# Per-group RMSNorm statistics, and the sum of squares moved beside the residual adds

## What was changed

The statistics of a norm are computed and used by group of four tiles: the squares and 1/rms of group g+1 stand in the program ahead of the scaling and transposing of group g. For the second and the third norm the squares are no longer in the norm. They are emitted right behind the residual adds of each tile, in the output projection and in the last MLP block; their elementwise result, which nobody reads, goes to the start of `hT`.

```diff
@@ -317,33 +317,43 @@
             def rows(t):
                 return 128 if t < NT else NS
 
-            def norm_to_hT(j, o_tmp):
+            def norm_sq(t, junk_ap, junk_names):
+                r = rows(t)
+                S.op('act', lambda e, t=t, r=r: e.activation(out=junk_ap[0:r, :], in_=x_sb[0:r, t, :], func=AF.Square,
+                                                             accum_out=ss[0:r, t:t + 1]),
+                     reads=[('x', t)], writes=list(junk_names) + [('ss', t)])
+
+            def norm_to_hT(j, o_tmp, presq=False):
                 S.region = 'norm'
                 junk = A.bf16(o_tmp, [D])
                 xn = [A.bf16(o_tmp + 512 + i * 2048, [4, D]) for i in range(2)]
-                for t in range(17):
-                    r = rows(t)
-                    S.op('act', lambda e, t=t, r=r: e.activation(out=junk[0:r, :], in_=x_sb[0:r, t, :], func=AF.Square,
-                                                                 accum_out=ss[0:r, t:t + 1]),
-                         reads=[('x', t)], writes=['junk', ('ss', t)])
-                S.op('dve', lambda e: e.tensor_scalar(out=rs1[:, 0:17], in0=ss[:, 0:17], scalar1=1.0 / D, scalar2=EPS,
-                                                      op0=ALU.mult, op1=ALU.add),
-                     reads=[('ss', t) for t in range(17)], writes=['rs1'])
-                S.op('pool', lambda e: e.tensor_tensor(out=rstd[:, 0:17], in0=rs1[:, 0:17], in1=mhalf[:, 0:17], op=ALU.pow),
-                     reads=['rs1', 'mhalf'], writes=['rstd'])
-                for g in range(5):
+                groups = [list(range(4 * g, 4 * g + 4)) for g in range(4)] + [[16]]
+
+                def stage_sq(g):
+                    tiles = groups[g]
+                    if not presq:
+                        for t in tiles:
+                            norm_sq(t, junk, ['junk'])
+                    c0, c1 = tiles[0], tiles[-1] + 1
+                    S.op('dve', lambda e: e.tensor_scalar(out=rs1[:, c0:c1], in0=ss[:, c0:c1], scalar1=1.0 / D, scalar2=EPS,
+                                                          op0=ALU.mult, op1=ALU.add),
+                         reads=[('ss', t) for t in tiles], writes=[('rs1', g)])
+                    S.op('pool', lambda e: e.tensor_tensor(out=rstd[:, c0:c1], in0=rs1[:, c0:c1], in1=mhalf[:, c0:c1], op=ALU.pow),
+                         reads=[('rs1', g), 'mhalf'], writes=[('rstd', g)])
+
+                def stage_main(g):
                     buf = xn[g % 2]
-                    tiles = list(range(4 * g, 4 * g + 4)) if g < 4 else [16]
+                    tiles = groups[g]
                     for i, t in enumerate(tiles):
                         r = rows(t)
                         if (t % 2) == 0:
                             S.op('act', lambda e, t=t, r=r, i=i, buf=buf: e.activation(
                                 out=buf[0:r, i, :], in_=x_sb[0:r, t, :], func=AF.Copy, scale=rstd[0:r, t:t + 1]),
-                                reads=[('x', t), 'rstd'], writes=[('xn', g % 2, i)])
+                                reads=[('x', t), ('rstd', g)], writes=[('xn', g % 2, i)])
                         else:
                             S.op('dve', lambda e, t=t, r=r, i=i, buf=buf: e.tensor_scalar(
                                 out=buf[0:r, i, :], in0=x_sb[0:r, t, :], scalar1=rstd[0:r, t:t + 1], scalar2=None,
-                                op0=ALU.mult), reads=[('x', t), 'rstd'], writes=[('xn', g % 2, i)])
+                                op0=ALU.mult), reads=[('x', t), ('rstd', g)], writes=[('xn', g % 2, i)])
                     if g < 4:
                         for kc in range(8):
                             b = bank()
@@ -376,6 +386,12 @@
                             S.op('dve', lambda e, b=b, kc=kc: e.tensor_scalar(
                                 out=hT[:, kc, SEQ:TC], in0=Pb(b)[:, kc * 16:(kc + 1) * 16], scalar1=gcol[:, j, kc:kc + 1],
                                 scalar2=None, op0=ALU.mult), reads=[PSR(b), ('gcol', j)], writes=[('hT', kc, 4)])
+
+                stage_sq(0)
+                for g in range(5):
+                    if g + 1 < 5:
+                        stage_sq(g + 1)
+                    stage_main(g)
 
             def hT_reads(kcs=range(8), gs=range(5)):
                 return [('hT', kc, g) for kc in kcs for g in gs]
@@ -861,6 +877,7 @@
                     S.op('dve', lambda e, b=b, t=t, r=r, nb=nb: e.tensor_tensor(out=x_sb[0:r, t, nb * 512:(nb + 1) * 512],
                                                                                 in0=x_sb[0:r, t, nb * 512:(nb + 1) * 512], in1=Pf(b)[0:r, :], op=ALU.add),
                          reads=[PSR(b), ('x', t)], writes=[('x', t)])
+                norm_sq(t, hT[:, 0, 0:1024], [('hT', 0, 0), ('hT', 0, 1)])
 
             def sample_head(h):
                 hb = h % 2
@@ -1010,7 +1027,7 @@
                 S.op('pool', lambda e, fb=fb, i2=i2: e.dma_start(out=wd[i2], in_=wd_v[:, fb * 4:(fb + 1) * 4, :]),
                      reads=['phaseB_ok'], writes=[('wd', i2)] + extra, dma=True)
                 if fb == 0:
-                    norm_to_hT(1, o_nt)
+                    norm_to_hT(1, o_nt, presq=True)
                     S.region = 'B'
                 if fb == 1:
                     pre_gen = prefetch_c()
@@ -1042,6 +1059,10 @@
                         S.op('dve', lambda e, b=b, t=t, r=r, nb=nb: e.tensor_tensor(out=x_sb[0:r, t, nb * 512:(nb + 1) * 512],
                                                                                     in0=x_sb[0:r, t, nb * 512:(nb + 1) * 512], in1=Pf(b)[0:r, :], op=ALU.add),
                              reads=[PSR(b), ('x', t)], writes=[('x', t)])
+                    if fb == NFB - 1:
+                        S.region = 'norm'
+                        norm_sq(t, hT[:, 0, 0:1024], [('hT', 0, 0), ('hT', 0, 1)])
+                        S.region = 'B'
             for _ in pre_gen:
                 pass
             dbg('x2', x_sb, [128, 17, D], [('x', t) for t in range(17)])
@@ -1058,7 +1079,7 @@
             S.barrier(old=['B'], new=['norm'])
             S.region = 'C'
             S.op('pool', lambda e: e.memset(fss, 1.0), writes=['fss0'])
-            norm_to_hT(2, o_nt)
+            norm_to_hT(2, o_nt, presq=True)
             S.region = 'C'
             def c_main(t):
                 r = rows(t)
```

## The program it belongs to

```python
def rmsnorm(x, g):
    y = x * rsqrt(mean(x * x, axis=-1, keepdims=True) + EPS)
    return y * g

h = rmsnorm(x, norm_mix);  z = h @ w_in               # norm 0
mix = concat(mlstm(z), conv(z))
x = x + mix @ w_out
hf = relu(rmsnorm(x, norm_mlp) @ w_up)                # norm 1
x = x + (hf * hf) @ w_down
gate = sigmoid(rmsnorm(x, norm_ple) @ w_ple_gate)     # norm 2
x = x + gate * (p @ w_ple_proj)
y = rmsnorm(x, norm_final)
```

## Where the time went without the edit

| quantity | before |
|---|---|
| time, two runs | 1401.20 and 1376.67 us (median 1388.94) |
| profiled execution, its own time | 1378.35 us |
| its span on the slowest core | 1376.6 us |
| spans of the eight cores | 1368.0 to 1376.6 us |
| TensorE busy | 976.4 us (71%) |
| VectorE busy | 667.8 us (49%) |
| ScalarE busy | 416.6 us (30%) |
| GpSimd busy | 110.9 us (8%) |
| chain that ended last, by engine | TensorE 63%, VectorE 10%, DMA 9%, ScalarE 8% |
| of it the squares of the norms (line 326) | 3% |
| mean granted TensorE clock of the cores | 0.843 to 0.872 of full speed |

### Profiler output for the unedited kernel

How to read it: one execution, slowest core, us unless ns; L and a number is a source line. 1 busy time by engine, 2 the same in 40 slices (tenths; PEclk the granted TensorE clock), 3 DMA queues, 4 the chain that set the end, 5 groups by cost and what they waited for, 6 DMA issues and landing times.

```text
span 1376.6 us, 19267 instructions; the slowest of 8 cores (1368.0 to 1376.6 us)
## 1 busy us (share of the span) xinstructions
PE 976.4 (71%) x5384; PEld 488.3 (35%) x5384; DVE 667.8 (49%) x1339; ACT 416.6 (30%) x962; POOL 110.9 (8%) x165
## 2 busy tenths in 40 slices
PE   0419964739386472386613999999999999982796
PEld 0414432314143231144303444444444444431443
DVE  0414650363635436145513375655647556461497
ACT  6511211434435143012156303121120211217554
POOL 0110011030111102000000000000000000000033
PEclk9858986959688695687755899999999999995699
DMA  8136748023040200613251644221213210000033
GB/s 246 2 8 44 47 25 69 3 21 42 3 62 3 31 3 1 123 62 101 87 117 25 99 77 81 48 48 31 32 31 56 38 31 1 1 1 0 1 123 124
DMA packets 85433, 67.05 MB, mean 49 GB/s; under 512 B 43634, under 2 KB 73090, under 8 KB 84818
## 3 DMA queue, kind: packets, MB, share of 16 engines
q0 software_dynamic: 46096, 28.86, 18.2%
q1 hardware_dynamic: 39234, 36.98, 10.6%
HBM read 81.63 MB, written 13.08 MB: 69 GB/s over the span
## 4 chain that ended last, share of the span: by engine, by line
PE 63%; DVE 10%; DMA 9%; ACT 8%; issue 6%; POOL 1%; SPq 1%; DVEq 0%; ACTq 0%; POOLq 0%
PE psum L387 58%; ACT arena L326 3%; PE psum L353 3%; DMA arena<-w_in 3%; ACT arena L340 2%; DMA arena<-w_out 2%; DMA arena<-xp 1%; DMA arena<-wvscr 1%; DMA arena<-pp 1%; DVE arena L861 1%; ACT arena L777 1%; DVE arena L766 1%; SPq L294 1%; DVE arena L780 1%; POOL arena L332 1%
## 5 line engine op out<-in xcount | busy, mean ns | idle before, releaser
L387 PE MATMUL psum<-arena 128*128 128x512 bf16 (+5 forms) x4588 | 889.8, 351 | 85.4 <-DMA arena<-w_in 35.2
L387 PEld LDWEIGHTS psum<-arena 128*128 128x128 bf16 (+1 forms) x4588 | 410.9, 99 | 545.5 <-issue 138.2
L1042 DVE TENSOR_TENSOR arena<-arena,psum 128x512 f32<-128x512 f32 (+1 forms) x272 | 185.7, 687 | 45.9 <-PE psum L387 41.9
L1029 ACT ACTIVATE arena<-psum 128x512 f32<-128x512 f32 (+1 forms) x160 | 78.8, 514 | 354.2 <-PE psum L387 354.2
L1031 DVE TENSOR_TENSOR arena<-arena,psum 128x512 bf16<-128x512 f32 (+1 forms) x160 | 90.6, 583 | 129.8 <-ACT arena L1029 129.8
L353 PE MATMUL psum<-arena 128*128 128x128 bf16 x384 | 41.1, 303 | 141.8 <-ACT arena L340 141.8
L353 PEld LDWEIGHTS psum<-arena 128*128 128x128 bf16 x384 | 38.6, 142 | 144.6 <-issue 144.6
L326 ACT ACTIVATE arena<-arena 128x1024 bf16<-128x1024 f32 (+1 forms) x51 | 53.9, 1057 | 47.7 <-SPq L63 36.6
L697 DVE CAST arena<-psum 128x128 bf16<-128x128 f32 x64 | 18.6, 291 | 97.9 <-ACT arena L694 97.9
L813 PE MATMUL psum<-arena 128*128 128x128 bf16 x64 | 7.5, 309 | 70.8 <-DVE arena L806 70.8
L934 ACT ACTIVATE arena<-arena 128x128 f32<-128x128 f32 x64 | 22.9, 396 | 64.6 <-DVE arena L936 63.7
(11 more groups left out here) (169 smaller groups left out, 678.1 us busy)
## 6 DMA issues: line engine op xcount, KB each, us to landing
arena<-xp SPq DMA_DIRECT2D x16, 512.0 KB, 11.9
arena<-w_up POOLq DMA_DIRECT2D x8, 1024.0 KB, 8.8
arena<-w_down POOLq DMA_DIRECT2D x8, 1024.0 KB, 8.6
yp<-arena SPq DMA_DIRECT2D x16, 512.0 KB, 2.6
arena<-w_in POOLq DMA_DIRECT2D x28, 256.0 KB, 18.9
arena<-gscr SPq DMA_DIRECT2D x4, 1024.0 KB, 18.2
arena<-wvscr SPq DMA_DIRECT2D x4, 1024.0 KB, 5.0
sCo<-arena SPq DMA_DIRECT2D x4, 1024.0 KB, 5.2
```

What stands on the lines that cost most here:

```text
L387: inst = e.matmul(out_ap, l, r, start=(i == 0), stop=(i == n - 1))
L1029: S.op('act', lambda e, b=b, rt=rt, ncol=ncol: e.activation(out=rt[:, 0:ncol], in_=Pf(b)[:, 0:ncol], func=AF.Relu), reads=[PSR(b)], writes ...
L1042: S.op('dve', lambda e, b=b, t=t, r=r, nb=nb: e.tensor_tensor(out=x_sb[0:r, t, nb * 512:(nb + 1) * 512], in0=x_sb[0:r, t, nb * 512:(nb + 1 ...
```

## Forecast, written ahead of the run

In the three norms TensorE waits for ScalarE's chain. Savings of 21, 22.5 and 6.7 us sum to 50, less 1 to 2: from 1376.7 to 1328, stated as 1331 us for a possible disturbed execution, range 1317 to 1352.

## Measured

Run time went down by 3.0%.

The change makes the kernel faster: 1342.73 us median (1335.49 to 1483.36, 11 runs) beside 1388.34 us median of before (1375.90 to 1534.28, 10 runs). The ratio is 0.970, 95% interval 0.9645 to 0.9757, so about 41 us of 1376. The comparisons leave out executions in which the cores of one die are slower than the others at a lower granted clock (1483.36 us, its clocks 0.74 to 0.76 beside 0.84 to 0.85), or which are over 1.5% above the kernel's fastest.

What follows compares the result with a forecast made beforehand.

Steps and rivals of the forecast that it cites:

- the first norm's term: First norm, ScalarE the limit: chain work begun at 37.32 us ends as if begun at 30.6; 6.7 us saved.
- Second norm, forecast 21 us: Second norm, before the first scaling: of 25.0 us only two weight-load issues and a 4-column power stay; 21 us saved.
- Third norm, forecast 22.5 us: Third norm, before the first scaling: of 25.6 us the last tile's square, small operation and power stay; 22.5 us saved.
- 1 to 2 us for delayed sample heads: Sample heads: moved squares delay their short ScalarE operations, giving back 1 to 2 us of the gain.
- The rival: TensorE loses rest, clock falls 6%, 976 us busy become 1035; time about 1388 us; chance of within 2% 0.05.

## Looking back

### Why the prediction was right, and where its sum was not

The main cause of the gain is that the 17 sums of squares of the second and of the third norm left ScalarE's chain, where TensorE waited for them, for places where ScalarE was idle beside slower work. With the new order by groups alone and the squares kept inside the norms, the kernel took 0.992 of before; with the squares moved, 0.970; with the squares moved and the first norm put back to its old order, 0.964. With the moved squares left out altogether it took 0.970 as well, so they cost nothing that shows where they stand now. From the quicker time before, 1376.7 us, the forecast came to 1328; the fastest was 1335.49, and the 7 us between them are about the first norm's term.

- *Second norm, forecast 21 us.* From the last state store to the first scaling it fell from 25.1 to 3.95 us, 21.2 us; the power over 4 columns took 1.05 us, as estimated. To the first MLP matmul 20.0 us arrive, as the groups that follow are 1.2 us slower in all. Right.
- *Third norm, forecast 22.5 us.* From the last MLP matmul to the first scaling it fell from 26.6 to 2.75 us, 23.9 us. Right, a little small: the last tile's square, which I counted, need not be waited for, since only the last group uses it.
- *First norm, forecast 6.7 us.* This step failed: the convolution's weight loads, which follow the gate computation, were issued at a median of 92.9 us instead of 91.6. I took ScalarE's own work as the only limit. Two waits that the old order had hidden came up. The evictions of group 0 waited 10 us for the norm's weight column, loaded behind `x` and landing at 31.5 us; before the change they ran at 41 us and never saw it. And the load of the 8 gate columns stands on GpSimd behind the norm's last power, which moved from 34 to 59 us; TensorE then waited 5.0 to 6.8 us for it, and in one profiled execution 26 and 32 us on two cores. With both loads issued early the gate matmuls started at 60.2 to 61.5 us instead of 72.5 to 74.6, and at 64.9 to 66.9 before the change. That is 5 us won instead of 6.7, because the weight column ahead of `x` put the first scaling at 21.2 us; the nine squares between the groups cost 11.2 us as reckoned, so the model of ScalarE held once the waits were gone. But ScalarE wasn't the limit of this stage even before: TensorE has a pause of its own in these matmuls, 3.7 to 10.5 us before the change, which in the changed kernel the wait for the gate columns covered. And VectorE's addition behind them needs the gates' biases, whose second load landed at 72.8 to 77.0 us before the change and at 70.7 to 72.3 with both loads early. So with both loads early the convolution's loads came only 4.1 us earlier than in the changed kernel and 2.8 us earlier than before.
- *1 to 2 us for delayed sample heads.* Not seen: from the wait for `w_out` to the end of the last state store it was 157.2 us before (550.37 to 707.52) and 157.1 after (554.40 to 711.47); from the first matmul on `w_out` the median of eight cores was 137.9 before and 138.1 and 139.3 in two executions after.
- *The rival, a granted clock that falls by 6% once the pauses are gone, so that TensorE's 976 us busy become 1035.* It fell. TensorE was busy for 966.9 to 976.4 us on the eight cores before and for 970.7 to 978.4 after. In 470 us of the MLP before and 467 us after (core 5) the granted clock was 1.00, the upper level of 2.4 GHz, in both:

```profile
762.00:1232.00 470.00, 466.25 (x2393) 212.46 (x2392) 279.23 (x451) 84.38 (x177) 13.11 (x16) 1.00 0.25 42
```

```profile
747.00:1214.00 467.00, 463.15 (x2382) 211.26 (x2381) 277.64 (x447) 100.22 (x205) 12.17 (x15) 1.00 0.25 42
```

(The columns are the stretch, its length, busy time and count of TensorE's matmuls, its weight loads, VectorE, ScalarE and GpSimd, then granted clock, DMA share and GB/s.)

So the sum is 20.0 + 23.9 - 1.3 = 42.6 us (the first two from core 5, the last from the medians of the convolution's loads) against a measured 41, where I had 50 less 1 to 2: the first norm's term is what was too large.

### What to carry to other kernels

A reduction that only feeds a scale belongs right behind the write that completes its input, if that engine idles there; reordering within the stage helps little as long as all the work stays on the engine that limits it (here 8 us of 44). When a stage is made to start or run earlier, list every operand of its first instructions, the small ones too, and everything that stands behind it in the same engine's program: a 4 KB column and a 16 KB load took back what the overlap with 8 MB of loads should have given. Then look at what the stage behind it already waits for: here the bias load and TensorE's pause would have left 2.8 us even with those two out of the way. A statistic that moves later on an engine moves later all that the engine issues after it.

### What the runs showed of the hardware

The two loads of the gates' biases (`bgi`, `bgf`, line 313 of the changed kernel) spread 4 numbers over 128 partitions and 16 tiles each, as 2048 packets of 16 bytes. In every kernel the first lands at 57 to 60 us on nearly all cores (62.7 on one), the second mostly at 70 to 74. In the execution with the long waits it landed at 96.5 and 92.6 us on cores 2 and 3: between 62 and 76 us 53 packets a microsecond moved there, beside 104 on core 0 between 62 and 66. Issued at 38 us on both, the time to landing (DMA view), core 0, then core 3:

```profile
arena<-bgf SPq DMA_DIRECT2D x1, 32.0 KB, 34.2
```

```profile
arena<-bgf SPq DMA_DIRECT2D x1, 32.0 KB, 54.0
```

The load of the 8 gate columns brings 16 KB, also in packets of 16 bytes. It took 12.7 us on core 5 of the changed kernel, 13.2 us on core 0 of another execution and 33.3 us on its core 3, while the 1024 KB loads of `w_up` in the same kernel took 8.8 us. Little of that is its own: in the kernel before its packets moved between 56 and 59 us, 19 us behind its issue and as the first bias load ended, and in the four profiled executions that issue it at 60 us it landed 0.3 to 1.6 us behind the second bias load on all 32 cores, the two late ones too. So the 20 us more on two cores come with a bias load that is 20 us late there; why that load slowed down isn't shown, nor does any run move it, so that it holds the others up is read from the times alone. VectorE's first addition on the gates needs it in every kernel, which would also fit such runs of the kernel before. The Trainium skill, page "DMA: Bandwidth & Descriptors", section "Rules for kernel authors", says of many small transfers that under 64 KB one pays mostly overhead; no run here tests it on the gate columns alone.

TensorE's pause sits at the same place of its program, after 70 of the 128 gate matmuls. It is there on every core, in every kernel, where these start before 67 us, and absent on all where they start at 70.9 us or later; of the eight cores that started between, at 67.2 to 68.7 us, five had it and three not. It lasted 2.1 to 11.2 us and ended at 69.5 to 79.6 us, wherever the matmuls began. The traces tie it to the fetch of instructions: in all 29 cases TensorE went on 2.2 to 2.5 us after a packet of 16 KB had started on the profile's instruction queue q8 (core 5 of the kernel before: pause from 67.98 to 73.37 us, packet at 70.92). On the three cores without the pause that packet had come at 56.7 to 57.4 us. Why it comes so late on the others isn't shown; it starts 0.5 to 3.7 us ahead of the landing of the second bias load. The Trainium skill, page "Runtime: NRT & Kernel Launch", section "Instruction fetch mechanics", describes fetching in blocks that is mostly hidden; here up to 11.2 us weren't hidden.
